# The loads, the residual and the norm around the dense layer of a two-layer decoder step, rearranged

## The chip, the cores and the metric

The kernel runs on one core of one Trainium2 chip. The metric is the device time of one execution in microseconds. All data are float32; the large products are done in three matmuls on high and low parts, as told below.

## What is computed

One inference step of two layers for 256 prompt tokens and 64 sample tokens (8 sequences of 8), 1024 wide. Each layer has a conditioning vector (one for the prompt, one for each sample sequence) that a large matrix turns into six shifts, scales and gates. What matters of the reference:

```python
def adaln_params(c, w, b):
    mod = jax.nn.silu(c) @ w + b                 # w: 1024 x 6144
    return jnp.split(mod[:, None, :], 6, axis=-1)

def modulate(x, g, shift, scale):
    return rmsnorm(x, g) * (1 + scale) + shift

def run_layer(l, x, c, buf, pos, chunk):
    sh1, sc1, gt1, sh2, sc2, gt2 = adaln_params(c, ada_w[l], ada_b[l])
    h = modulate(x, norm1_g[l], sh1, sc1)
    z = h @ w_in[l]                              # 1024 x 1536
    ...
    x = x + gt1 * mix
    h = modulate(x, norm2_g[l], sh2, sc2)
    if l % 2 == 0:
        f = swiglu(h, ffn_w1[l // 2], ffn_w3[l // 2], ffn_w2[l // 2])
    else:
        f = moe_swiglu(h, router_w[l // 2], moe_w1[l // 2], moe_w3[l // 2], moe_w2[l // 2])
    x = x + gt2 * f
    return x, new_buf, v
```

Layer 0 ends with the dense SwiGLU (hidden width 3584), layer 1 with eight experts of the same width, two of which each token takes.

## The kernel before

**Layout.** The activations lie transposed: `x`, `hf` (the normed activations) and their two parts `h_hi` and `h_lo` have 128 features on the partitions, eight such groups (index k), and 320 tokens along the free dimension. ScalarE and VectorE treat the groups in four pairs. PSUM is `ps`, eight banks of 512 columns.

**Weight blocks.** A weight is cut into blocks of 512 x 512, 1 MB each, that pass through a ring `raw` of RAW = 6 slots. SyncE loads them in the one order that `PARTS` (L93) lists; block u takes slot u % 6, and `load` (L436) waits until block u - 6 has been used. A block of a product is *split*: ScalarE copies it to the rounded `w_hi` (`hi`, L703; `hi_to(s)` catches up to split block s), VectorE subtracts and gets `w_lo` (`lo`, L1053), and its slot is free when that is done (`lo_ready`). TensorE then does three matmuls for each piece: hi x hi, hi x lo, lo x hi (`up`, L1900; `project_in`, L1736). There are SPL = 3 places for split blocks, so the high part of block s waits until TensorE has used block s - 3.

**Conditioning.** `ada_w` goes through the same ring in *units* of 128 rows x 2048 columns, 1 MB each, that are not split: TensorE multiplies the raw unit by 32 columns of the conditioning vectors (`ada`, L1654; 4 matmuls of two passes each), and its slot is free when that is done (`plain_used`). Eight units make a *group*. ScalarE then copies the sums to `modrow` (`ada_rows`, L732), TensorE turns them (`ada_tr`, L1670), and VectorE adds the bias and writes `mod` (`ada_add`, L1103). Group `NEXT` (4) holds the first two chunks of layer 1's conditioning, group `SELF_A[1]` (5) the middle two, `SELF_B[1]` (6) the last two.

**Order of the work.** Each engine runs its own list, written out by hand and tied to the others by semaphores. Layer 0: input projection, mixer, output projection (`project_out`), norm, dense layer. Then layer 1: norm, input projection, mixer, output projection, router and experts. Groups of conditioning units are set between these.

*The gap ahead of the dense layer.* Behind the output projection VectorE adds the gated result to `x` pair by pair (`residual`, L1290), ScalarE squares the pairs, TensorE sums the squares (`sum_squares`, L1679), ScalarE takes the root, VectorE the reciprocal (`norm_rstd`). Then for each pair VectorE scales (`scale_pair`, L1151), ScalarE applies gain and shift (`norm_affine`, L772), ScalarE copies to `h_hi`, VectorE subtracts to `h_lo` (`lo_pair`, L1162). In `norm_affine` the copy of pair b stands behind the affine of pair b + 1. TensorE does all eight units of group `NEXT` behind the sum of squares (L1897) and then the blocks of the dense layer (L1928): block 0 and 1 are w1, 2 and 3 are w3, each of 48 matmuls.

*The gap behind the dense layer.* The product with w2 is accumulated over seven steps in `facc` (SBUF) by `ffn_add` (L1341). Behind the last step's two blocks VectorE adds both halves to `facc` (L1374, L1386) and does the residual from there:

```python
        ffn_add(0, s1 + 37, 14)
        ve.wait_ge(f_add, 15)
        for k in range(0, KB, 2):
            residual(0, 5 * KD, k, facc[:, k:k + 2, :])
        lo_to(S_IN[1] + 1)
```

`lo_to(S_IN[1] + 1)` and `lo_to(S_IN[1] + 2)` (L1378, L1391) split the first two blocks of layer 1's input projection there. TensorE sums the squares, does the eight units of group `SELF_A[1]` (L1972) and then the projection's six blocks. Between these stand the units of group `SELF_B[1]`, two ahead of each block from the third on, and the pooling products, which wait for VectorE's `pooled` (L1229).

Of the kernel before, what the change touches and what calls it, by code (L numbers as in the profile page):

```python
# [30 lines left out]
P = 128  # L31
# [48 lines left out]
def mixer_parts(l):  # L80
# [5 lines left out]
    if l == 0:  # L86
# [7 lines left out]
         [("ada", 4), ("ffn", 0, 2), ("ada", 4), ("ffn", 0, N_FFN - 2), ("in", 1, 2),  # L94
          ("ada", 8)] + mixer_parts(1)[3:])
# [51 lines left out]
def write_program(nc, ctx, d, o):  # L147
# [287 lines left out]
    def _(sp):  # L435
# [51 lines left out]
        load_ada(NEXT, 0, 4)  # L487

        w = (d['ffn_w1'][0], d['ffn_w3'][0], d['ffn_w2'][0])
        for j, src in enumerate(step_units(*w, 0)):  # L490
            if j == 2:
                load_ada(NEXT, 4, 8)
            load(U_OF_SPLIT[S_FFN + j], src)
# [8 lines left out]
        load_in(1, 0)  # L502
        load_in(1, 1)
        load_ada(SELF_A[1], 0, 8)
# [194 lines left out]
    def _(act):  # L699
# [58 lines left out]
        def norm_std(l, which):  # L758
            n = 2 * l + which
            for k in range(0, KD, 2):  # L760
# [5 lines left out]
                if n == 2 and k == 4:  # L766
                    hi_to(S_IN[1] + 2)
# [4 lines left out]
        def norm_affine(l, which):  # L772
            n = 2 * l + which
            for b in range(KD // 2 + 1):
                if b < KD // 2:
                    act.wait_ge(scaled, 4 * n + b + 1)
                    for k in (2 * b, 2 * b + 1):
                        a.activation(hf[:, k, 0:NP_TOK], hf[:, k, 0:NP_TOK], ACT.Identity,
                                     scale=gain[:, l, which, k, 0:1],
                                     bias=mod[:, l, 3 * KD * which + k, 0:1]).then_inc(affine, 1)  # L780
                if n == 1 and b == 2:
                    ada_rows(NEXT)
                if b >= 1 and n < 3:
                    act.wait_ge(affine, 8 * n + 2 * b)
                    a.activation(h_hi[:, 2 * b - 2:2 * b, 0:T], hf[:, 2 * b - 2:2 * b, :], ACT.Copy).then_inc(hhi, 1)
                if n == 2 and b == 3:
                    ada_rows(SELF_A[1])
# [22 lines left out]
        def project_in(l):  # L810
            s = S_IN[l]
            hi_to(s + 3)
# [87 lines left out]
        s0 = S_FFN  # L900
        hi_to(s0 + 4)
# [140 lines left out]
    def _(ve):  # L1042
# [146 lines left out]
        def project_in(l):  # L1189
            s = S_IN[l]  # L1190
            if l == 0:
                lo_to(s + 2)
                weights_in(0)
            lo_to(s + 3)
            if l:
                ada_add(SELF_A[1])
# [92 lines left out]

        def residual(l, mod_chunk, k, src):  # L1290
# [83 lines left out]
        ffn_add(0, s1 + 37, 14)  # L1374
        ve.wait_ge(f_add, 15)
        for k in range(0, KB, 2):
            residual(0, 5 * KD, k, facc[:, k:k + 2, :])
        lo_to(S_IN[1] + 1)  # L1378
        ve.wait_ge(f_add, 15)
        for k in range(KB, KD, 2):  # L1380
# [4 lines left out]
            half = facc[:, k:k + 2, :]  # L1385
# [738 lines left out]
```

## Time and profile before

| | |
|---|---|
| median of 3 runs | 1594.52 us (1593.87 to 1595.95) |
| profiled execution | 1594.57 us, of which the span 1592.9 us |
| mean granted TensorE clock | 0.978 |
| busy share of the span | TensorE 97%, VectorE 74%, ScalarE 59%, GpSimd 5% |
| HBM traffic | 309 GB/s over the span |

The span is the time from the first to the last instruction of one execution. A busy TensorE is not TensorE at its peak, as the ends of pipelined matmuls are modelled. A wait is put down to the semaphore that came last. Times in the rows count from the start of the span. The gap ahead of the dense layer lies at 155 to 175 us, the one behind it at 472 to 490 us; the experts run from about 640 us to the end.

### The profile page before, as it was taken

To read this page: it belongs to the slowest core of one execution; us is meant where nothing else is said; L and a number is where in the kernel's file an instruction comes from. 1 tells how busy PE (TensorE), PEld (TensorE's weight loads), DVE (VectorE), ACT (ScalarE), POOL (GpSimd) and SP (SyncE) were. 2 spreads that over 40 slices of the span, in tenths; PEclk is the share of its full clock that TensorE was granted. 3 is DMA by queue.
4 is the path that set the end of the run, shared out by engine and by line. 5 is a ranking of instruction groups with operands and counts; after the bars stand their busy time and mean duration, and the time that the engine had idled before them with its cause. 6 is when DMAs were issued, how large, how long until landed. Compare 5 with 4: busy or idle time off the path is not lost.

```text
span 1592.9 us, 21808 instructions
## 1 busy us (share of the span) xinstructions
PE 1540.5 (97%) x8061; PEld 1302.0 (82%) x8061; DVE 1181.2 (74%) x956; ACT 945.7 (59%) x721; POOL 74.0 (5%) x115
## 2 busy tenths in 40 slices
PE   6899899999999997999999999999999999999997
PEld 3669699999996796888888888888888888888885
DVE  3465544444465657888888888898898888889997
ACT  3343433333333534777777777777777777777774
POOL 4100000000001001000000000000000000001001
PEclk9999899999999987999999999999999999999999
DMA  9975954444438574999999999999999999999993
GB/s 342 377 255 203 363 181 157 153 137 157 143 121 319 200 246 144 364 380 362 406 376 367 397 375 371 396 377 368 398 375 363 406 368 376 396 372 376 392 388 132
DMA packets 234538, 493.00 MB, mean 309 GB/s; under 512 B 10219, under 2 KB 16235, under 8 KB 229370
## 3 DMA queue, kind: packets, MB, share of 16 engines
q1 hardware_dynamic: 226086, 472.82, 80.7%
q0 software_dynamic: 6112, 19.10, 3.3%
q10 hardware_dynamic: 2308, 0.64, 0.2%
q8 instruction: 21, 0.34, 0.1%
q14 instruction: 11, 0.09, 0.0%
HBM read 482.39 MB, written 10.36 MB: 309 GB/s over the span
## 4 chain that ended last, share of the span: by engine, by line
PE 91%; DMA 4%; DVE 3%; ACT 1%; issue 0%; SPq 0%; DVEq 0%
PE ps L1644 20%; PE ps L1646 20%; PE ps L1645 20%; PE ps L1908 4%; PE ps L1910 4%; PE ps L1909 4%; DMA raw<-in_ada_w 3%; PE ps L1920 2%; PE ps L1918 2%; PE ps L1919 2%; PE ps L2061 2%; PE ps L1666 2%; PE ps L1869 1%; PE ps L1870 1%; PE ps L1871 1%; PE ps L1795 1%
## 5 line engine op out<-in xcount | busy, mean ns | idle before, releaser
L1061 DVE TENSOR_TENSOR w_lo<-raw,w_hi 128x2048 fp32r<-128x2048 f32 x366 | 835.1, 2290 | 176.8 <-ACT w_hi L715 175.6
L715 ACT ACTIVATE w_hi<-raw 128x2048 fp32r<-128x2048 f32 x366 | 701.8, 1918 | 261.7 <-PE ps L1646 163.8
L1644 PE MATMUL ps<-w_hi,split 128*128 128x512 f32 x1392 | 549.4, 395 | 1.7 <-DVE sp_ L1100 1.7
L1646 PE MATMUL ps<-w_hi,split 128*128 128x512 f32 x1392 | 543.0, 390 | 0.0
L1645 PE MATMUL ps<-w_lo,split 128*128 128x512 f32 x1392 | 542.5, 390 | 0.0
L1644 PEld LDWEIGHTS ps<-w_hi,split 128*128 128x128 f32 x1392 | 262.0, 188 | 57.6 <-DVE w_lo L1061 3.0
L1646 PEld LDWEIGHTS ps<-w_hi,split 128*128 128x128 f32 x1392 | 261.7, 188 | 55.3
L1645 PEld LDWEIGHTS ps<-w_lo,split 128*128 128x128 f32 x1392 | 262.1, 188 | 52.4
L1908 PE MATMUL ps<-split,w_hi 128*128 128x320 f32 x448 | 139.2, 311 | 0.0
L1909 PE MATMUL ps<-split,w_hi 128*128 128x320 f32 x448 | 138.9, 310 | 0.0
L1910 PE MATMUL ps<-split,w_lo 128*128 128x320 f32 x448 | 138.8, 310 | 0.0
L1056 DVE TENSOR_TENSOR w_lo<-raw,w_hi 128x2048 fp32r<-128x2048 f32 x32 | 73.8, 2308 | 67.5 <-ACT w_hi L709 67.4
L709 ACT ACTIVATE w_hi<-raw 128x2048 fp32r<-128x2048 f32 x32 | 61.1, 1911 | 47.5 <-PE ps L1910 17.8
L1908 PEld LDWEIGHTS ps<-split,w_hi 128*128 128x128 f32 x448 | 84.5, 189 | 1.7 <-issue 1.7
L1909 PEld LDWEIGHTS ps<-split,w_hi 128*128 128x128 f32 x448 | 84.5, 189 | 0.0
L1910 PEld LDWEIGHTS ps<-split,w_lo 128*128 128x128 f32 x448 | 84.5, 189 | 0.0
L987 ACT ACTIVATE split<-ps 128x512 fp32r<-128x512 f32 x56 | 33.5, 599 | 63.4 <-PE ps L2061 63.4
L1666 PE MATMUL ps<-raw,cT 128*32 128x512 f32 x384 | 53.3, 666 | 15.7 <-DMA raw<-in_ada_w 15.7
L1918 PE MATMUL ps<-split,w_hi 128*128 128x320 f32 x208 | 64.3, 309 | 0.0
L1919 PE MATMUL ps<-split,w_hi 128*128 128x320 f32 x208 | 64.3, 309 | 0.0
L1920 PE MATMUL ps<-split,w_lo 128*128 128x320 f32 x208 | 64.3, 309 | 0.0
L1346 DVE TENSOR_TENSOR plain<-plain,ps 128x1280 f32<-128x1280 f32 x13 | 19.3, 1488 | 38.5 <-PE ps L1920 38.5
(342 smaller groups left out, 1312.7 us busy)
## 6 DMA issues: line engine op xcount, KB each, us to landing
raw<-in_moe_w SPq DMA_DIRECT2D x336, 1024.0 KB, 7.4
raw<-in_ffn_w SPq DMA_DIRECT2D x42, 1024.0 KB, 5.0
raw<-in_ada_w SPq DMA_DIRECT2D x40, 1024.0 KB, 7.8
raw<-in_w_in SPq DMA_DIRECT2D x12, 1024.0 KB, 11.6
raw<-in_ada_w SPq DMA_DIRECT2D x16, 512.0 KB, 10.7
raw<-in_w_out SPq DMA_DIRECT2D x8, 1024.0 KB, 8.8
item_rows<-plain POOLq DMA_DIRECT2D x12, 512.0 KB, 7.5
plain<-in_x_prompt SPq DMA_DIRECT2D x2, 512.0 KB, 3.7
```

What stands on the lines that cost most here:

```text
L715: a.activation(w_hi[:, (s0 + j) % SPL], raw[:, (u0 + j) % RAW], ACT.Copy).then_inc(hi_ready, 1)
L1061: v.tensor_tensor(w_lo[:, (s0 + j) % SPL], raw[:, (u0 + j) % RAW], w_hi[:, (s0 + j) % SPL].bitcast(F32), ALU.subtract).then_inc(lo_ready, 1)
L1644: t_.matmul(out, a_hi, b_hi, start=first_, stop=False)
L1645: t_.matmul(out, a_hi, b_lo, start=False, stop=False)
L1646: return t_.matmul(out, a_lo, b_hi, start=False, stop=last_)
L1666: ins = t_.matmul(ps[QROWS * j:QROWS * (j + 1), ROW_BANK[g], :], cT[:, k, :], raw[:, u % RAW, j, :], start=(i == 0), stop=(i == n_units - 1))
L1908: t_.matmul(out, wh[:, k, mc], h_hi[:, kk, 0:T], start=(kk == 0), stop=False)
L1909: t_.matmul(out, wh[:, k, mc], h_lo[:, kk, 0:T], start=False, stop=False)
L1910: ins = t_.matmul(out, wl[:, k, mc], h_hi[:, kk, 0:T], start=False, stop=(kk == KD - 1))
L1918: t_.matmul(out, wh[:, k, mc], gh[:, k, :], start=(k == 0), stop=False)
L1919: t_.matmul(out, wh[:, k, mc], gl[:, k, :], start=False, stop=False)
L1920: ins = t_.matmul(out, wl[:, k, mc], gh[:, k, :], start=False, stop=(k == KB - 1))
```

## The change

1. *Ring order* (`PARTS`, SyncE's list). Ahead of the dense layer: the first two dense blocks come first, then all eight units of group `NEXT`, then the other dense blocks. Ahead of layer 1's input projection: block 0, six units of `SELF_A[1]`, block 1, the last two units.
2. *TensorE's list.* Six units in each gap; units 6 and 7 stand behind the first block of the dense layer and of the projection. The transposes of group `NEXT` move into the middle of dense block 1.
3. *ScalarE's list.* `norm_affine` copies each pair right behind its affine. `ada_rows(NEXT)` moves behind the norm, and `ada_rows(SELF_A[1])` behind it too, with the high part of the projection's block 1 ahead of it.
4. *VectorE's list.* The last step of w2 is not added to `facc`. Behind the step before it, `residual_part` adds the gated `facc` to `x` for all four pairs, without raising `x_new`; then `residual` adds the gated last step out of PSUM. The splits of the projection's blocks 0 and 1 move behind the residual and behind the norm.

What is computed stays the same; the sum of w2's last step and the rest is formed in `x`.

The diff, without its context:

```diff
@@ PARTS
 PARTS = ([("ada", 4), ("in", 0, 1), ("ada", 4)] + mixer_parts(0)[1:] +
-         [("ada", 4), ("ffn", 0, 2), ("ada", 4), ("ffn", 0, N_FFN - 2), ("in", 1, 2),
-          ("ada", 8)] + mixer_parts(1)[3:])
+         [("ffn", 0, 2), ("ada", 8), ("ffn", 0, N_FFN - 2), ("in", 1, 1), ("ada", 6), ("in", 1, 1),
+          ("ada", 2)] + mixer_parts(1)[3:])
@@ SyncE
         load_mixer(0)
-        load_ada(NEXT, 0, 4)
...
             if j == 2:
-                load_ada(NEXT, 4, 8)
+                load_ada(NEXT, 0, 8)
...
         load_in(1, 0)
+        load_ada(SELF_A[1], 0, 6)
         load_in(1, 1)
-        load_ada(SELF_A[1], 0, 8)
+        load_ada(SELF_A[1], 6, 8)
@@ ScalarE, norm_std
-                if n == 2 and k == 4:
-                    hi_to(S_IN[1] + 2)
@@ ScalarE, norm_affine
-            for b in range(KD // 2 + 1):
-                if b < KD // 2:
-                    act.wait_ge(scaled, 4 * n + b + 1)
-                    for k in (2 * b, 2 * b + 1):
-                        a.activation(hf[:, k, 0:NP_TOK], hf[:, k, 0:NP_TOK], ACT.Identity,
-                                     scale=gain[:, l, which, k, 0:1],
-                                     bias=mod[:, l, 3 * KD * which + k, 0:1]).then_inc(affine, 1)
-                if n == 1 and b == 2:
-                    ada_rows(NEXT)
-                if b >= 1 and n < 3:
-                    act.wait_ge(affine, 8 * n + 2 * b)
-                    a.activation(h_hi[:, 2 * b - 2:2 * b, 0:T], hf[:, 2 * b - 2:2 * b, :], ACT.Copy).then_inc(hhi, 1)
-                if n == 2 and b == 3:
-                    ada_rows(SELF_A[1])
+            for b in range(KD // 2):
+                act.wait_ge(scaled, 4 * n + b + 1)
+                for k in (2 * b, 2 * b + 1):
+                    a.activation(hf[:, k, 0:NP_TOK], hf[:, k, 0:NP_TOK], ACT.Identity,
+                                 scale=gain[:, l, which, k, 0:1],
+                                 bias=mod[:, l, 3 * KD * which + k, 0:1]).then_inc(affine, 1)
+                act.wait_ge(affine, 8 * n + 2 * b + 2)
+                a.activation(h_hi[:, 2 * b:2 * b + 2, 0:T], hf[:, 2 * b:2 * b + 2, :], ACT.Copy).then_inc(hhi, 1)
@@ ScalarE, project_in
+            if l:
+                hi_to(s + 2)
+                ada_rows(SELF_A[1])
             hi_to(s + 3)
@@ ScalarE, dense layer
         s0 = S_FFN
+        ada_rows(NEXT)
         hi_to(s0 + 4)
@@ VectorE, project_in
+            if l:
+                lo_to(s + 2)
+                ada_add(SELF_A[1])
             lo_to(s + 3)
-            if l:
-                ada_add(SELF_A[1])
@@ VectorE
+        def residual_part(l, mod_chunk, k, src):
+            gt = mod[:, l, mod_chunk + k:mod_chunk + k + 2, :]
+            for q in range(2):
+                v.scalar_tensor_tensor(out=x[:, k + q, 0:NP_TOK], in0=src[:, q, 0:NP_TOK], scalar=gt[:, q, 0:1],
+                                       in1=x[:, k + q, 0:NP_TOK], op0=ALU.mult, op1=ALU.add)
+            step(v.tensor_tensor(smp[:].rearrange("p k (b t) -> p k b t", t=TS),
+                                 src[:, :, NP_TOK:T].rearrange("p k (b t) -> p k b t", t=TS),
+                                 gt[:, :, 1:ROWS].unsqueeze(3).to_broadcast([P, 2, NSEQ, TS]), ALU.mult))
+            step(v.tensor_tensor(x[:, k:k + 2, NP_TOK:T], x[:, k:k + 2, NP_TOK:T], smp[:], ALU.add))
@@ VectorE, end of the dense layer
-        ffn_add(0, s1 + 37, 14)
-        ve.wait_ge(f_add, 15)
+        ve.wait_ge(f_add, 14)
+        for k in range(0, KD, 2):
+            residual_part(0, 5 * KD, k, facc[:, k:k + 2, :])
+        ve.wait_ge(split_used, s1 + 37)
         for k in range(0, KB, 2):
-            residual(0, 5 * KD, k, facc[:, k:k + 2, :])
-        lo_to(S_IN[1] + 1)
-        ve.wait_ge(f_add, 15)
+            residual(0, 5 * KD, k, ps[:, k:k + 2, :])
         for k in range(KB, KD, 2):
...
-            half = facc[:, k:k + 2, :]
-            v.tensor_tensor(half, half, ps[:, k:k + 2, 0:T], ALU.add).then_inc(f_add, 1)
-            ve.wait_ge(f_add, 16 + (k - KB) // 2)
-            residual(0, 5 * KD, k, half)
-        lo_to(S_IN[1] + 2)
+            residual(0, 5 * KD, k, ps[:, k:k + 2, :])
+        lo_to(S_IN[1] + 1)
@@ TensorE, project_in, ahead of a block
+                    if l and j == 1:
+                        ada(SELF_A[1], 6, 8)
@@ TensorE
-        ada(NEXT, 0, 8)
+        ada(NEXT, 0, 6)
...
-        def up(wh, wl, r, bank0, fresh=False):
+        def up(wh, wl, r, bank0, fresh=False, turn=None):
             for k in range(KB):
+                if turn is not None and k == 2:
+                    ada_tr(turn)
...
-            up(*unit(S_FFN + j), j % 2, 4 * (j // 2), j < 2)
-            if j == 0:
-                ada_tr(NEXT)
+            if j == 1:
+                ada(NEXT, 6, 8)
+            up(*unit(S_FFN + j), j % 2, 4 * (j // 2), j < 2, NEXT if j == 1 else None)
...
         sum_squares(8, 0, KD, 0)
-        ada(SELF_A[1], 0, 8)
+        ada(SELF_A[1], 0, 6)
```

How instructions move on three queues. The first is SyncE's, from the last loads of layer 0's output projection (`in_w_out`) on, before:

```order
L442 DMA raw<-in_ada_w 128x2048 x2
L442 DMA raw<-in_w_out 128x4x512 x2
L442 DMA raw<-in_ada_w 128x2048 x4
L442 DMA raw<-in_ffn_w 128x4x512 x2
L442 DMA raw<-in_ada_w 128x2048 x4
L442 DMA raw<-in_ffn_w 128x4x512 x2
```

and after:

```order
L442 DMA raw<-in_ada_w 128x2048 x2
L442 DMA raw<-in_w_out 128x4x512 x2
L442 DMA raw<-in_ffn_w 128x4x512 x2
L442 DMA raw<-in_ada_w 128x2048 x8
L442 DMA raw<-in_ffn_w 128x4x512 x2
```

The first two dense blocks (`in_ffn_w`) moved ahead of all eight conditioning units (`in_ada_w`).

The second is ScalarE's in the gap ahead of the dense layer: the root (L741), the affines (`hf<-hf,mod,gain`), the copies to `h_hi` (`split<-hf`), `ada_rows` (`modrow`), and the high parts of dense blocks 2 and 3 (`w_hi`). Before:

```order
L741 ACTIVATE rstd<-ps,eps 128x320
L778 ACTIVATE hf<-hf,mod,gain 128x256 x4
L785 ACTIVATE split<-hf 128x640
L778 ACTIVATE hf<-hf,mod,gain 128x256 x2
L737 ACTIVATE modrow<-ps 128x512
L785 ACTIVATE split<-hf 128x640
L778 ACTIVATE hf<-hf,mod,gain 128x256 x2
L785 ACTIVATE split<-hf 128x640 x2
L709 ACTIVATE w_hi<-raw 128x2048 x2
```

and after:

```order
L741 ACTIVATE rstd<-ps,eps 128x320
L775 ACTIVATE hf<-hf,mod,gain 128x256 x2
L779 ACTIVATE split<-hf 128x640
L775 ACTIVATE hf<-hf,mod,gain 128x256 x2
L779 ACTIVATE split<-hf 128x640
L775 ACTIVATE hf<-hf,mod,gain 128x256 x2
L779 ACTIVATE split<-hf 128x640
L775 ACTIVATE hf<-hf,mod,gain 128x256 x2
L779 ACTIVATE split<-hf 128x640
L737 ACTIVATE modrow<-ps 128x512
L709 ACTIVATE w_hi<-raw 128x2048 x2
```

The first copy moved ahead of the second affine, and `modrow` from between the pairs to behind the last copy.

The third is VectorE's behind the dense layer: the adds to `facc` (`plain<-plain,ps`), the residual (the rows on `x` and `smp`), and the split of a projection block (`w_lo`). Before, from the last two adds on:

```order
L1346 TENSOR_TENSOR plain<-plain,ps 128x1280 x2
L1294 SCALAR_TENSOR_TENSOR x<-plain,mod,x 128x256 x2
L1298 TENSOR_TENSOR smp<-plain,mod 128x128
L1301 TENSOR_TENSOR x<-x,smp 128x2x64
L1294 SCALAR_TENSOR_TENSOR x<-plain,mod,x 128x256 x2
L1298 TENSOR_TENSOR smp<-plain,mod 128x128
L1301 TENSOR_TENSOR x<-x,smp 128x2x64
L1056 TENSOR_TENSOR w_lo<-raw,w_hi 128x2048
L1386 TENSOR_TENSOR plain<-plain,ps 128x640
L1294 SCALAR_TENSOR_TENSOR x<-plain,mod,x 128x256 x2
```

and after, from the last of four pairs of `residual_part` to the third pair out of PSUM:

```order
L1291 SCALAR_TENSOR_TENSOR x<-plain,mod,x 128x256 x2
L1293 TENSOR_TENSOR smp<-plain,mod 128x128
L1296 TENSOR_TENSOR x<-x,smp 128x2x64
L1302 SCALAR_TENSOR_TENSOR x<-ps,mod,x 128x256 x2
L1306 TENSOR_TENSOR smp<-ps,mod 128x128
L1309 TENSOR_TENSOR x<-x,smp 128x2x64
L1302 SCALAR_TENSOR_TENSOR x<-ps,mod,x 128x256 x2
L1306 TENSOR_TENSOR smp<-ps,mod 128x128
L1309 TENSOR_TENSOR x<-x,smp 128x2x64
L1302 SCALAR_TENSOR_TENSOR x<-ps,mod,x 128x256 x2
L1306 TENSOR_TENSOR smp<-ps,mod 128x128
L1309 TENSOR_TENSOR x<-x,smp 128x2x64
```

The adds of the last step are gone, the residual stands twice (from `facc` and from PSUM), and the split of the projection's first block moved behind the fourth pair.

## Rows read from the trace of the kernel before

**Rows 1.** The page: the chain that ended last, by engine.

```profile
PE 91%; DMA 4%; DVE 3%; ACT 1%; issue 0%; SPq 0%; DVEq 0%
```

**Rows 2.** The expert stage: busy time by engine; TensorE's costliest weight loads there.

```profile
640.00:1560.00 920.00, 920.00 (x4194) 761.02 (x4193) 817.62 (x456) 692.05 (x463) 19.20 (x27) 1.00 1.02 380
L1644 PEld LDWEIGHTS ps<-w_hi,split 128*128 128x128 f32 x1323 | 248.4, 188 | 52.2 <-DVE w_lo L1061 3.0
```

**Rows 3.** TensorE in time, first gap: start, duration, line, operation, [idle before, releaser].

```profile
155.00 4.47 PE L1683 MATMUL ps<-hf,ones 128*128 128x320 f32 x16
159.40 3.64 PE L1666 MATMUL ps<-raw,cT 128*32 128x512 f32 x32
165.47 1.07 PE L1666 MATMUL ps<-raw,cT 128*32 128x512 f32 x8 [2.42 <-DMA raw<-in_ada_w]
...
172.87 1.93 PE L1666 MATMUL ps<-raw,cT 128*32 128x512 f32 x8 [0.49 <-DMA raw<-in_ada_w]
```

**Rows 4.** VectorE in time, first gap.

```profile
150.78 2.29 DVE L1056 TENSOR_TENSOR w_lo<-raw,w_hi 128x2048 fp32r<-128x2048 f32 x1
...
166.91 0.82 DVE L1166 TENSOR_TENSOR split<-hf,split 128x640 fp32r<-128x640 f32 x1 [1.78 <-ACT split L785]
...
204.71 1.49 DVE L1334 TENSOR_TENSOR plain<-plain,ps 128x1280 f32<-128x1280 f32 x1 [2.74 <-PE ps L1910]
```

**Rows 5.** SyncE's queue in time, first gap.

```profile
124.60 16.00 SPq L442 DMA_DIRECT2D raw<-in_ffn_w  x2
160.53 2.90 SPq L442 DMA_DIRECT2D raw<-in_ada_w  x4
```

**Rows 6.** TensorE in time, second gap.

```profile
472.03 2.31 PE L1683 MATMUL ps<-hf,ones 128*128 128x320 f32 x8
...
478.09 4.50 PE L1666 MATMUL ps<-raw,cT 128*32 128x512 f32 x40
...
488.00 1.93 PE L1666 MATMUL ps<-raw,cT 128*32 128x512 f32 x8 [1.38 <-DMA raw<-in_ada_w]
```

**Rows 7.** VectorE in time, second gap.

```profile
468.04 0.87 DVE L1294 SCALAR_TENSOR_TENSOR x<-plain,mod,x 128x256 f32<-128x256 f32 x2
...
469.36 2.28 DVE L1056 TENSOR_TENSOR w_lo<-raw,w_hi 128x2048 fp32r<-128x2048 f32 x1
...
475.70 0.29 DVE L1301 TENSOR_TENSOR x<-x,smp 128x128 f32<-128x128 f32 x1
...
485.59 0.83 DVE L1166 TENSOR_TENSOR split<-hf,split 128x640 fp32r<-128x640 f32 x1 [1.78 <-ACT split L785]
```

**Rows 8.** ScalarE in time, first gap and the dense layer's start.

```profile
163.77 1.09 ACT L778 ACTIVATE hf<-hf,mod,gain 128x256 f32<-128x256 f32 x2 [3.73 <-DVE hf L1160]
...
166.16 0.72 ACT L785 ACTIVATE split<-hf 128x640 fp32r<-128x640 f32 x1
169.16 1.09 ACT L778 ACTIVATE hf<-hf,mod,gain 128x256 f32<-128x256 f32 x2 [2.28 <-DVE hf L1160]
...
190.63 1.24 ACT L893 ACTIVATE plain<-ps 128x1280 f32<-128x1280 f32 x1 [4.20 <-PE ps L1910]
...
197.73 1.92 ACT L709 ACTIVATE w_hi<-raw 128x2048 fp32r<-128x2048 f32 x1 [4.06 <-PE ps L1910]
```

**Rows 9.** VectorE's residual by form, 140 to 480 us: minimum, median, maximum ns; first, last.

```profile
L1294 DVE SCALAR_TENSOR_TENSOR x<-ps,mod,x x8: 474/476/484, 148.2 to 155.6; 128x256 f32<-128x256 f32 x8
L1294 DVE SCALAR_TENSOR_TENSOR x<-plain,mod,x x8: 478/479/485, 466.7 to 475.0; 128x256 f32<-128x256 f32 x8
```

**Rows 10.** ScalarE in time, second gap and the projection.

```profile
482.45 1.09 ACT L778 ACTIVATE hf<-hf,mod,gain 128x256 f32<-128x256 f32 x2 [3.73 <-DVE hf L1160]
...
505.25 1.02 ACT L815 ACTIVATE pp<-ps 128x1024 f32<-128x1024 f32 x1 [7.66 <-PE ps L1797]
```

**Rows 11.** Windows as in rows 2: busy by engine, then granted clock, DMA share, GB/s.

```profile
167.00:177.00 10.00, 8.00 (x32) 2.87 (x33) 2.94 (x6) 2.31 (x4) 0.00 (x0) 0.50 1.02 415
...
517.00:521.00 4.00, 2.84 (x18) 2.29 (x15) 1.39 (x10) 1.36 (x3) 0.00 (x0) 1.00 0.86 299
```

## The prediction

> **What bounds the kernel now.** First the page's chain of waits [rows 1]: TensorE is 91% of it, so what leaves TensorE's queue ahead of some point brings all that follows forward. Whether the long tail takes such a shift is read from the expert stage [rows 2]: TensorE is busy for 920 of 920 us there, and its weight loads waited 3.0 us in all for a split of VectorE. That stage has a length of its own and starts where the work before it ends. What is left are the stretches in which TensorE stands. Two lie around the dense layer, and the change works on both.
>
> The first gap, TensorE [rows 3]. The sum of squares ends at 159.5 (155.00 + 4.47). Four conditioning units follow at once, 32 passes in 3.64 us, 0.91 us a unit. The other four begin one by one from 165.47 to 172.87, each behind a wait for its transfer, 2.47 us apart, and the first dense block only behind the last, at 174.8 (172.87 + 1.93). The data were there earlier: the low part of the first pair of activations was done at 167.73 (166.91 + 0.82) [rows 4]. So the order of loads, and no arithmetic, holds 7.1 us. Why the four are late stands in SyncE's queue [rows 5]: two dense blocks went out from 124.60 to 140.6, and the last four units only from 160.53, just behind the use of the first units, whose ring slots they take. The first of them was usable 4.9 us later.
>
> The second gap reads the same way [rows 6]: five units in 4.50 us from 478.09, then three that wait for transfers, the last from 488.00 to 489.93, and the input projection of layer 1 behind it, though its first pair was ready at 486.4 (485.59 + 0.83) [rows 7]. Here the sum of squares waits too, for x: it starts at 472.03, when w2's last block is done, but VectorE had put a weight split of 2.28 us between its pairs (469.36) and ends the last pair at 475.99, so the sum ends only at 478.1, where the units begin: 6.1 us for what took 4.5 in gap 1.
>
> **First gap, part by part.** (1) Ring: the two dense blocks take the first two units' places in SyncE's queue and go out before 124.6; units 2 and 3 go where the blocks stood (124.6, 140.2), units 0 and 1 before. Unit 5, the last of the six, takes the slot of dense block 1 and waits for its split: 150.78 + 2.29 = 153.1 [rows 4]. At 4.9 us it is usable at 158.0, before the sum of squares ends; unit 4 earlier. Units 6 and 7 go out when units 0 and 1 are used, 160.5 and 161.4, and are there by 165.4 and 167.9. (2) TensorE: six units from 159.5 end at 164.9. (3) ScalarE copies each pair right behind its affine: the first affine ends at 164.86 [rows 8], the copy takes 0.72, VectorE's low part 0.82 and each hand-over some hundredths, so the first pair is ready at 166.5. Each pair behind it costs VectorE the scaling (1.43, from the low part's end at 167.73 to the affine at 169.16 [rows 4, 8]) and a low part, 2.2 us, so they follow at 168.7, 170.9 and 173.1 at the latest. (4) The dense layer starts at 166.5. A block of 48 matmuls takes 197.73 - 190.63 = 7.1 us [rows 8], so block 0 reaches the second pair at 170.0 and meets no late one. Four blocks (28.4), units 6 and 7 set between block 0 and 1 (1.8) and the transposes (0.4) end at 197.1. Now they end at 204.7, where VectorE's product starts [rows 4]. **Gain 7.6 us.** Cover for what moves behind: ScalarE's high part of block 2 now waits until units 6 and 7 are used (175.4); with 1.92 for it and 2.29 for each low part, blocks 2 and 3 are split at 179.6 and 182.5 or up to a us later for the small work between. TensorE wants them at 182.8 and 190. Were that cover gone, the delay would be those us alone. SyncE stops for all eight units before its loop; that point stays at 175, and the loads behind it are wanted from 184 on.
>
> **Second gap, part by part.** (5) Residual in two parts. w2's last block starts at 472.1 - 7.1 = 465.0, the one before it at 457.9. VectorE's add behind that start takes 1.5 (the same size as the product of rows 4), so the four pairs out of the sum in SBUF, 1.36 each (468.04 to 469.36 [rows 7], 0.04 for the added wait), run from 459.5 to 465.0 while TensorE works. Out of PSUM follow two pairs, the third when half of the last block is done (468.6), the fourth from 472.2 to 473.6. The adds to the sum behind 465 and the split between are gone. TensorE's sum has no late pair and takes 4.3 to 4.5 as in gap 1: it ends at 476.4, not 478.1.
>
> Reading PSUM in place of SBUF is the step that could cost: the rows show 476 ns out of PSUM and 479 ns out of SBUF [rows 9], so I take nothing. The Trainium skill, VectorE: DVE Perf Modes, section on the TRN2 errata, gives a VectorE operation with a PSUM source 62 cycles more than one with SBUF sources; by that the last pair, with three such operations, would come 0.2 us later (an estimate at the page's 0.96 GHz), still before TensorE wants it. The rows do not show that difference, and the sum is the same by either.
>
> (6) Five units take slots that dense blocks free; the sixth takes that of the projection's block 0, whose split moves behind the residual (473.6 + 2.3 = 475.9). At 4.9 us it is usable at 480.8, wanted at 476.4 + 5 x 0.9 = 480.9. The six end at 481.9. (7) From the end of the sum to the first affine it takes 482.45 - 478.1 = 4.3 us [rows 6, 10]: affine at 480.7, first pair ready at 483.5 as in (3). Block 0 runs to 490.6, units 6 and 7 to 492.4. (8) Block 1 is the new risk. Its load waits until unit 0 is used (477.3) and stands next in line behind the sixth unit: usable at 483.3. Its high part now comes behind the whole norm on ScalarE, whose fourth copy ends at 489.0, so high part 490.9, low part 493.2. TensorE stands 0.8 us there and ends block 1 with the transposes at 493.2 + 7.5 = 500.7; now it ends at 505.2, where ScalarE's copy starts [rows 10]. That is 4.5. (9) SyncE waits for that split until 493.2 before it issues two units and the fourth block. By 2.45 us a transfer the six outstanding from 478 end at 495, and these three follow without a hole: 502.6, wanted by ScalarE at 502.4. I leave 0.2 us: **gain 4.3 us.**
>
> **Sum.** 7.6 + 4.3 = 11.9 us off the profiled execution's 1594.57, which stands 0.05 above the median of the three runs: **1582.7 us.** For the clock I take nothing. It was at half from 167 to 177 [rows 11], where single units came between stops, and the last unit of gap 2 took 1.93 in place of 0.9. After the change TensorE stands once for 1.6 us in each gap, between dense work; in the four us around 518 it stood for 1.16 and the clock stayed full [rows 11]. No row has a stop of just that length, so it is bounded: no loss at one end, at the other what the half level took in gap 1, 2.2 us into the dense work, or 1.1 us a gap.
>
> **Rivals.** (A) The clock falls all the same in one gap or both: gain 9.7 or 10.8, or 9 with a stop that grows, 1583.8 to 1585.6. For it: it fell in both gaps before. Chance 0.13. (B) Block 1 of the projection comes late. If the six transfers outstanding from 478 shared the bandwidth, it would be there with the last at 495, split at 499.4, block 1 would end at 506.9, the second gap would lose 1.7 and 5.9 remain: 1588.7. Against it: four units with dense loads behind them became usable one by one, 2.47 us apart [rows 3]. Smaller forms, a few us late, are likelier. Chance 0.08. (C) Nothing arrives at the end, as the experts go at the pace of their transfers (DMA share 1.02 in their stage [rows 2]): 1594.6. Against it the 3.0 us of waiting in 920. Chance 0.03. (D) Slower: the half level holds through the first dense blocks, as units 6 and 7 cut them and a block may start in a stop. Half speed doubles the 7.1 us of a block, so the gain is gone after 1.7 blocks; over three blocks it takes 21.3: 1604.0. Against it: the rows show 2.2 us. Chance 0.03. That the change does not do what it says I exclude: the order of the instructions shows each move.
>
> **Numbers.** Forecast 0.70 (gain 10.5 to 13.5, own range 1581.0 to 1584.1), A 0.13, B 0.08, C 0.03, D 0.03, and 0.03 for a wait that I do not see, gain 2 to 6. The range goes down to 1580.5, in case each stop is a us shorter, and up to 1588.5, over A and the smaller forms of B. A measurement of this kernel can tell 0.2%, 3.2 us. Faster by more: 0.70 + 0.13 + 0.08 + 0.02 = 0.93; within it 0.04; slower 0.03.
>
> **What would show it.** Right: six units in one piece behind each sum of squares, without a wait for a transfer; the first dense matmul near 166.5 and VectorE's first product near 197; in the second gap, counted from the start of its sum, the sum's end after 4.3 us, the projection after 11.4, its block 1 0.8 us behind units 6 and 7; full clock between. Wrong: a wait for DMA before unit 5 or 6, a stop of over 2 us before block 1, half clock behind either stop, or a later stretch that grows by what these two lose.

## The result, and the profile after

The changed kernel takes 1589.42 us, the median of seven runs (1586.36 to 1592.71), against 1593.87 us for seven runs of the kernel before beside them: ratio 0.9968, 95% interval 0.9952 to 0.9983. That is 4.5 us less where 11.9 were forecast, and outside the range. The profiled execution took 1592.71 us, the slowest of the seven (span 1591.0 us); so its trace tells where time goes in a stretch, and its total tells little.

The page's chain is as before [rows 1]:

```profile
PE 90%; DMA 4%; DVE 3%; ACT 1%; issue 1%; SPq 0%; ACTq 0%; DVEq 0%
```

TensorE in time, first gap:

```profile
158.84 4.47 PE L1686 MATMUL ps<-hf,ones 128*128 128x320 f32 x16
163.24 5.36 PE L1669 MATMUL ps<-raw,cT 128*32 128x512 f32 x48
170.47 0.38 PE L1915 MATMUL ps<-split,w_hi 128*128 128x320 f32 x1 [1.88 <-DVE split L1162]
...
177.67 1.92 PE L1669 MATMUL ps<-raw,cT 128*32 128x512 f32 x16
```

ScalarE's SiLU that stood at 190.63 [rows 8]:

```profile
187.29 1.24 ACT L888 ACTIVATE plain<-ps 128x1280 f32<-128x1280 f32 x1 [2.13 <-PE ps L1917]
```

The six units stand in one piece behind the sum of squares, without a wait; in [rows 3] four of eight waited for transfers. The dense layer begins 11.63 us behind the start of the sum (170.47 - 158.84), and the SiLU comes 28.45 us behind it, against 35.63: 7.2 us gained. The whole of it stands 3.8 us late (158.84 against 155.00), which the stage table below takes up.

TensorE in time, second gap and projection:

```profile
468.69 4.47 PE L1686 MATMUL ps<-hf,ones 128*128 128x320 f32 x16
473.09 5.43 PE L1669 MATMUL ps<-raw,cT 128*32 128x512 f32 x48
480.32 0.39 PE L1800 MATMUL ps<-split,w_hi 128*128 128x320 f32 x1 [1.80 <-DVE split L1162]
...
487.53 1.93 PE L1669 MATMUL ps<-raw,cT 128*32 128x512 f32 x16
489.77 0.41 PE L1800 MATMUL ps<-split,w_hi 128*128 128x320 f32 x1 [0.32 <-DVE w_lo L1052]
...
512.38 0.70 PE L1828 MATMUL ps<-plain,mix 128*128 128x256 f32 x2 [2.76 <-DVE plain L1246]
```

ScalarE in the same stretch:

```profile
493.69 1.92 ACT L709 ACTIVATE w_hi<-raw 128x2048 fp32r<-128x2048 f32 x1 [3.58 <-DMA raw<-in_w_in]
497.55 1.02 ACT L810 ACTIVATE pp<-ps 128x1024 f32<-128x1024 f32 x1 [1.94 <-PE ps L1802]
...
501.91 1.92 ACT L709 ACTIVATE w_hi<-raw 128x2048 fp32r<-128x2048 f32 x1 [2.48 <-DMA raw<-in_w_in]
```

VectorE: block 1's low part, then block 3's and the start of the pooling:

```profile
487.42 2.29 DVE L1052 TENSOR_TENSOR w_lo<-raw,w_hi 128x2048 fp32r<-128x2048 f32 x1 [0.98 <-ACT w_hi L709]
...
503.86 2.29 DVE L1052 TENSOR_TENSOR w_lo<-raw,w_hi 128x2048 fp32r<-128x2048 f32 x1 [5.93 <-ACT w_hi L709]
506.07 1.28 DVE L1232 TENSOR_TENSOR plain<-pp 128x1080 f32<-128x1080 f32 x1
```

Down to ScalarE's copy of the pooling input (497.55, in [rows 10] 505.25) the gain holds: from the start of the sum 28.86 us, against 33.22 before. Then the high part of block 3 waits 2.48 us for its transfer, its low part follows, the pooling stands behind that on VectorE, and TensorE waits 2.76 us for the pooling. Before, it waited 1.2 us there:

```profile
518.48 0.70 PE L1823 MATMUL ps<-plain,mix 128*128 128x256 f32 x2 [1.16 <-DVE plain L1249]
```

Behind the stop of 2.76 us the clock falls, as the windows of the changed kernel (busy by engine, granted clock, DMA share, GB/s) show:

```profile
508.00:512.00 4.00, 1.62 (x16) 0.26 (x8) 3.86 (x17) 0.00 (x0) 0.00 (x0) 1.00 0.61 193
512.00:514.00 2.00, 1.62 (x9) 1.52 (x10) 0.33 (x4) 0.53 (x1) 0.00 (x0) 0.90 1.03 434
514.00:517.00 3.00, 3.00 (x10) 2.43 (x10) 0.00 (x0) 2.14 (x3) 0.00 (x0) 0.50 0.98 395
```

SyncE's queue says why block 3 is late:

```profile
472.52 0.33 SPq L442 DMA_DIRECT2D raw<-in_ada_w  x1
474.22 0.38 SPq L442 DMA_DIRECT2D raw<-in_w_in  x1
475.07 2.90 SPq L442 DMA_DIRECT2D raw<-in_ada_w  x4
478.58 0.38 SPq L442 DMA_DIRECT2D raw<-in_w_in  x1
489.74 0.80 SPq L442 DMA_DIRECT2D raw<-in_ada_w  x2
490.58 0.43 SPq L442 DMA_DIRECT2D raw<-in_w_in  x1
```

Block 3 is the last row. It is issued only behind the low part of block 1 (487.42 + 2.29 = 489.71), after two units, and lands 11.3 us later, at 502.

### The profile page after: what moved, and what is told of

Read it like the earlier page. It is cut to its first block, busy times and chain, and to the rows that moved or that the text cites. A ratio compares the mean times of both kernels' runs of the same rounds, so it can differ in the third digit from the quotient of the medians.

```text
span 1591.0 us, 21820 instructions
## 1 busy us (share of the span) xinstructions
PE 1541.1 (97%) x8061; PEld 1306.7 (82%) x8061; DVE 1183.0 (74%) x969; ACT 946.6 (59%) x721; POOL 70.7 (4%) x115
## 4 chain that ended last, share of the span: by engine, by line
PE 90%; DMA 4%; DVE 3%; ACT 1%; issue 1%; SPq 0%; ACTq 0%; DVEq 0%
PE ps L1647 19%; PE ps L1649 19%; PE ps L1648 19%; PE ps L1915 4%; PE ps L1916 4%; PE ps L1917 4%; PE ps L1925 2%; PE ps L1926 2%; PE ps L1927 2%; DMA raw<-in_w_in 2%; PE ps L2068 2%; DMA raw<-in_ada_w 1%; PE ps L1874 1%; PE ps L1669 1%; PE ps L1875 1%; PE ps L1876 1%
## 5 line engine op out<-in xcount | busy, mean ns | idle before, releaser
L1915 PE MATMUL ps<-split,w_hi 128*128 128x320 f32 x448 | 138.7, 310 | 1.9 <-DVE split L1162 1.9
L1916 PE MATMUL ps<-split,w_hi 128*128 128x320 f32 x448 | 138.4, 309 | 0.0
L709 ACT ACTIVATE w_hi<-raw 128x2048 fp32r<-128x2048 f32 x32 | 60.9, 1908 | 51.2 <-PE ps L1917 17.1
L1925 PE MATMUL ps<-split,w_hi 128*128 128x320 f32 x208 | 64.3, 309 | 0.0
L1926 PE MATMUL ps<-split,w_hi 128*128 128x320 f32 x208 | 64.3, 309 | 0.0
L1669 PE MATMUL ps<-raw,cT 128*32 128x512 f32 x384 | 48.3, 623 | 8.8 <-DMA raw<-in_ada_w 8.8
L1800 PE MATMUL ps<-split,w_hi 128*128 128x320 f32 x128 | 41.7, 326 | 3.4 <-DVE split L1162 1.8
```

Source lines behind the costliest of these rows:

```text
L1915: t_.matmul(out, wh[:, k, mc], h_hi[:, kk, 0:T], start=(kk == 0), stop=False)
L1916: t_.matmul(out, wh[:, k, mc], h_lo[:, kk, 0:T], start=False, stop=False)
L1925: t_.matmul(out, wh[:, k, mc], gh[:, k, :], start=(k == 0), stop=False)
L1926: t_.matmul(out, wh[:, k, mc], gl[:, k, :], start=False, stop=False)
```

## The experiments

All kernels' stretches stand in one table, in us, one profiled execution each, between rows that every trace has: (a) from the start to ScalarE's square root behind the sum of layer 0's second norm; (b) from there to the second SiLU; (c) to the square root behind the sum of layer 1's first norm; (d) to the copy of the pooling input; (e) to the second GELU of v; (f) to the end. The last column is the measured ratio to the kernel before, in the runs of the same session.

| kernel | a | b | c | d | e | f | ratio, 95% interval |
|---|---|---|---|---|---|---|---|
| before | 159.51 | 31.12 | 287.56 | 27.06 | 23.70 | 1063.95 | |
| before, again | 161.66 | 29.11 | 287.57 | 27.22 | 23.71 | 1064.03 | 0.9998, 0.9984 to 1.0012 |
| changed | 163.34 | 23.95 | 285.91 | 24.35 | 26.92 | 1066.53 | 0.9968, 0.9952 to 0.9983 |
| changed, again | 164.71 | 25.49 | 285.91 | 24.35 | 24.66 | 1064.28 | 0.9940, 0.9920 to 0.9961 |
| changed, third | 163.83 | 25.51 | 285.91 | 24.35 | 28.03 | 1064.17 | 0.9950, 0.9932 to 0.9968 |
| first gap alone | 164.44 | 25.48 | 287.58 | 26.35 | 23.71 | 1066.04 | 0.9954, 0.9935 to 0.9974 |
| second gap alone | 156.10 | 31.25 | 285.91 | 24.34 | 24.98 | 1065.92 | 1.0001, 0.9987 to 1.0015 |
| split first | 160.85 | 25.50 | 285.91 | 25.50 | 24.79 | 1065.25 | 0.9955, 0.9935 to 0.9975 |
| block 3 ahead | 163.33 | 23.96 | 285.91 | 24.35 | 23.69 | 1066.16 | 0.9946, 0.9927 to 0.9965 |
| fill | 157.62 | 23.96 | 285.91 | 24.36 | 28.52 | 1064.13 | 0.9945, 0.9927 to 0.9963 |
| both | 158.87 | 23.96 | 285.91 | 24.34 | 23.70 | 1065.32 | 0.9934, 0.9915 to 0.9954 |
| pooling first | 159.50 | 23.96 | 285.91 | 24.35 | 22.48 | 1065.30 | 0.9933, 0.9912 to 0.9955 |
| all three | 163.68 | 23.97 | 285.90 | 24.35 | 22.46 | 1064.04 | 0.9922, 0.9904 to 0.9940 |

The change works in (b), (c) and (d); (e) pays. Stretch (c) repeats within 0.02 us; (a) and (f) differ by one to two and a half us between executions of one kernel (f: 1066.53, 1064.28 and 1064.17 for the changed one). Both go with the granted clock. These are the windows of the first 156 us of four kernels: second gap alone and before, again (both with the old order of loads there), then fill and changed, again (both with the new one):

```profile
0.00:156.00 156.00, 136.82 (x822) 100.99 (x822) 82.39 (x152) 61.27 (x73) 29.53 (x61) 0.97 0.80 301
0.00:156.00 156.00, 134.62 (x797) 101.03 (x798) 81.09 (x147) 59.81 (x71) 29.54 (x61) 0.93 0.80 301
0.00:156.00 156.00, 135.69 (x815) 101.54 (x816) 82.34 (x152) 61.22 (x73) 29.46 (x61) 0.97 0.84 314
0.00:156.00 156.00, 133.80 (x776) 97.61 (x777) 77.57 (x144) 59.07 (x70) 29.48 (x61) 0.91 0.82 307
```

Added up over (a), the clock was at half for 10.2, 20.5, 10.2 and 27.3 us of these four, and over all profiles (a) grows with that time under either order: 156.10 and 157.62 us at 10.2, 158.87 to 160.85 at 17.1, 161.66 at 20.5, 163.83 to 164.71 at 27.3. In (f) it was at half for 43 to 44 us where (f) took up to 1064.28, and for 46 to 49 where it took 1065.25 or more. So a total comes from many runs, and the reasons from the stretches.

**The first session: theory T.** It said that the split of the projection's block 0, now behind the residual, frees its ring slot too late and so delays everything behind it. Four kernels ran. The first moves that split:

```diff
         ve.wait_ge(f_add, 14)
+        lo_to(S_IN[1] + 1)
         for k in range(0, KD, 2):
             residual_part(0, 5 * KD, k, facc[:, k:k + 2, :])
...
-        lo_to(S_IN[1] + 1)
         norm(1, 0)
```

> The changed kernel with one move: VectorE makes the low part of the input projection's block 0 (2.29 us) ahead of the four residual pairs out of the running sum, not behind all eight pairs. Theory T (what was lost behind the second gap was lost because that split came late: its ring slot, hence the transfer of unit 5 and all loads behind it, landed 2.5 us later, the pooling waited 2.76 us and the clock fell): ScalarE's high part of block 3 no longer waits for its transfer, the stop before the pooling products is at most 1.2 us, the clock stays full there, the tail starts 3 us earlier than in the changed kernel: 3 us less, some 1586.5. Rival R (the gains of the gaps are cancelled elsewhere, by layer 0 or by the experts): pooling stop may go but the time stays within 1 us of the changed kernel, 1589.

Its ScalarE rows:

```profile
490.91 1.91 ACT L709 ACTIVATE w_hi<-raw 128x2048 fp32r<-128x2048 f32 x1 [0.19 <-DMA raw<-in_w_in]
...
501.62 1.92 ACT L709 ACTIVATE w_hi<-raw 128x2048 fp32r<-128x2048 f32 x1 [1.97 <-DMA raw<-in_w_in]
```

The median is 1589.48 us, and T falls. Block 2 no longer waits (0.19 us, not 3.58), so the queue did move up; but block 3 starts 3.86 us behind the copy (501.62 - 497.76) where the changed kernel has 4.36, and TensorE still waits 2.3 us for the pooling. Counted from the root, SyncE issues block 3 after 17.9 us (490.12 - 472.26), in the changed kernel after 17.4 (490.58 - 473.20): what holds it is the low part of block 1 and the two units ahead of it, not the slot that T named. (Stretch (d) is 1.15 us longer here, as the clock was at half from 480 to 483 us, behind the stop of the second gap.)

The next two take the gaps apart: the edits of one gap as in the diff shown, the other gap as in the kernel before (in the norm's loop, by `if n == 2`).

```diff
+            if n == 2:
...
+                return
             for b in range(KD // 2):
```

> The first gap's edits alone (two dense blocks ahead of the eight units in the ring, six units in the gap, units 6 and 7 behind dense block 0, ScalarE's copies behind each affine in that norm); the second gap as in the kernel before. Theory T: the full 7.2 us of that gap arrive, less up to 1 us at the experts' start: 6 to 7.5 us under the kernel before. Rival R, loads of layer 0 slowed by the new ring order: 3 to 4 us of it are given back ahead of the gap, in the output projection of layer 0, in every run: 3 to 4 us under the kernel before.

> The second gap's edits alone (residual in two parts, six units, block 1 behind units 6 and 7, ScalarE's copies behind each affine in that norm); the first gap as in the kernel before. Theory T: 4.4 us gained to the projection's end and 3.2 lost at the pooling: 0.5 to 1.5 us under the kernel before, with a stop of 2.5 to 3 us ahead of the pooling products. Rival R: 3.5 to 4.5 us under the kernel before.

The first gap alone gives 7.3 us by its ratio (medians 1586.80 and 1594.17; interval 4.1 to 10.4), within the noise as much as the whole change; the second gap alone gives nothing that can be measured (1595.42). Its trace does show the gain, 1.65 us in (c) and some 2.7 in (d), and then a pooling stop of 2.4 us, 1.3 lost in (e), and 2.0 more in (f), which is such a difference between executions. The 3.1 us that (c) to (e) of this one execution keep lie outside the interval of the totals (from 2.1 us faster to 2.4 slower); (e) is longer in other executions, as told below. T's sum is near, its reason is not shown by it.

> The changed kernel as it is, for a second profile and a comparison on the same chip. Theory T: 4 to 5.5 us under the kernel before; the stop of 2.8 us ahead of the pooling products and the half clock behind it are there again; whether layer 0 again ends 3.8 us later than before is open: if it does not, that part is a matter of the single run. Rival R: layer 0 ends 3.8 us later again.

1587.27 us, with a stop of 2.1 us ahead of the pooling where T expected 2.8. Layer 0 ends late again, (a) 164.71 us, as rival R had it; what that is worth is taken up with the kernel before, below. Here the clock stayed full at the pooling, against T, but fell behind the first gap. Its windows, the stop and behind it:

```profile
169.00:172.00 3.00, 1.12 (x13) 0.24 (x6) 2.39 (x5) 2.94 (x6) 0.00 (x0) 1.00 1.02 426
172.00:176.00 4.00, 4.00 (x19) 4.00 (x19) 3.80 (x8) 3.18 (x6) 0.00 (x0) 0.63 1.01 397
```

The stop is the same 1.88 us as in the profile of the first session, where the clock stayed full. Stretch (b) takes 23.95 us in the one case and 25.49 in the other: rival A, 1.5 us, in four of the seven profiles that have the first gap's edits and nothing to fill the stop.

**The second session: theory U.** Two terms are mis-sized: the clock behind the stop, and block 3, which comes behind two units. One kernel loads block 3 ahead of them, one fills the stops with matmuls that nothing reads, one does both.

```diff
-          ("ada", 2)] + mixer_parts(1)[3:])
+          ("ada", 2)] + mixer_parts(1)[3:5] + [("in", 1, 1), ("ada", 2)] + mixer_parts(1)[7:])
...
-                if j > 1:
+                if j > 1 and (l == 0 or j != 3):
                     load_in(l, j)
+                if l == 1 and j == 2:
+                    load_in(l, 3)
```

> The changed kernel with one move in the ring: the input projection's block 3 is loaded ahead of two conditioning units (2 and 3 of the third group of layer 1), not behind them. Theory U (block 3 came late because its load can be issued only behind the low part of block 1 and stood behind two units, 2.5 us each, then): it lands 5 us earlier, ScalarE makes its high part without a wait for DMA, VectorE's pooling begins 2 to 2.5 us earlier, the stop ahead of the pooling products falls from 1.9 to 2.8 us to under 0.6 us, and from ScalarE's copy of the pooling input to the second GELU of v it takes 22.7 to 23.2 us, not 24.7 to 26.9: 1.5 to 3 us less than the changed kernel. Theory S (the two units set the stop, as TensorE uses them ahead of the pooling products): they come later now, a stop for DMA stands in TensorE's queue at the same place, no gain.

ScalarE's row of block 3, then TensorE's first pooling product:

```profile
499.25 1.98 ACT L711 ACTIVATE w_hi<-raw 128x2048 fp32r<-128x2048 f32 x1
```

```profile
510.78 0.70 PE L1830 MATMUL ps<-plain,mix 128*128 128x256 f32 x2 [1.16 <-DVE plain L1248]
```

The wait for DMA is gone, (e) is 23.69 us, and the clock stays full. So what (e) lost comes back when the transfer is in time. The expected size was missed: 22.7 to 23.2 us forgot that a stop of 1.16 us was there before the change too; the kernel that removes it comes below. The total does not show the gain: 1586.92 us, ratio 0.9946, where the changed kernel has 0.9940 and 0.9950 in two other sessions, and 1.5 to 3 us less were expected.

The kernel with the filler:

```diff
+        def fill(n):
+            for _ in range(n):
+                t_.matmul(ps[:, 6, 0:P], ones[:], ident[:], start=True, stop=True)
...
         ada(NEXT, 0, 6)
+        fill(7)
...
         ada(SELF_A[1], 0, 6)
+        fill(7)
```

> The changed kernel with seven matmuls of 128 columns that nothing reads (some 1.5 us) behind the six units of each gap, in the stop of 1.8 us. Theory U (in gap 1 the clock falls behind the stop in most executions and costs 1.6 us; in gap 2 in some): the clock stays full through both gaps in every profile, and from the end of the sum of squares to the first SiLU of layer 0 it takes 23.9 to 24.2 us, not 25.5: 1.5 to 2 us less than the changed kernel. Rival (the clock falls for the stretch before the stop, not for it): half clock behind the gap as before, time as the changed kernel or 0.2 us more.

Its windows over the first gap:

```profile
162.00:165.00 3.00, 2.88 (x26) 1.92 (x17) 2.39 (x5) 2.94 (x6) 0.00 (x0) 1.00 1.00 418
165.00:169.00 4.00, 4.00 (x29) 4.00 (x29) 3.71 (x8) 3.19 (x6) 0.00 (x0) 1.00 1.03 402
```

(b) is 23.96 us here and in the two later kernels with the filler: three of three at full clock, against three of seven without it. That fits U but is no proof by itself: at three in seven, three of three would come by chance with 0.08 (an estimate, (3/7) cubed). The pooling stop, left alone here, is 3.0 us, and (e) is 28.52. The total, 1585.85 us and 0.9945, can't be told from that of the changed kernel; 1.5 to 2 us less were expected.

> Both: block 3 ahead of the two units, and the seven matmuls in each gap. Theory U: 3 to 4.5 us less than the changed kernel, some 10 us under the kernel before. Rival (what is gained here is lost behind it, in layer 1 or at the experts): within 1.5 us of the changed kernel.

1583.63 us, 3.6 to 5.8 under the three medians of the changed kernel, which stem from other sessions; U expected 3 to 4.5. By its ratio it is 10.5 us under the kernel before.

> The kernel before as it is, for its second profile. Theory U (layer 0 takes some us more or less from one execution to the next, whatever the kernel): the ratio is 1 within 0.2%, and the sum of squares of layer 0's second norm starts anywhere from 151 to 160 us. Rival (the new ring order delays layer 0's output projection by 3 to 5 us): it starts at 155 or earlier, while the runs with the new order start at 156 to 160.

The ratio is 0.9998, and layer 0 takes 161.66 us to the mark of (a), more than four kernels with the new order (157.62, 158.87, 159.50, 160.85). The sum starts at 157.15 there, so the rival's bound is broken: (a) runs from 156.10 to 161.66 us with the old order and from 157.62 to 164.71 with the new, and goes with the clock, as the windows above show.

**The third session.** The pooling can go ahead of block 3's low part, since TensorE uses the pooling products first:

```diff
+            if l:
+                pooled(l)
             lo_to(s + 4)
-            pooled(l)
+            if l == 0:
+                pooled(l)
```

> The changed kernel with VectorE's pooling of layer 1 moved ahead of the low part of the projection's block 3 (the ring as in the changed kernel). Theory U (the pooling products wait only because that low part, late by its transfer, stands ahead of the pooling in VectorE's queue): the pooling begins some 4 us earlier, the stop ahead of the pooling products is gone, block 3 is split while TensorE works on the products or before, and from ScalarE's copy of the pooling input to the second GELU of v it takes 22.5 to 23 us, not 24.7 to 28.5, though ScalarE waits for block 3's transfer as before: 2 to 3 us less than the changed kernel. Rival (the late transfer itself sets the time): the stop moves to block 3's first matmul, 2 us or more there, no gain.

```profile
495.64 1.28 DVE L1235 TENSOR_TENSOR plain<-pp 128x1080 f32<-128x1080 f32 x1 [1.40 <-ACT hf L815]
496.96 4.24 DVE L1235 TENSOR_TENSOR plain<-plain 128x804 f32<-128x804 f32 x3
...
504.13 2.28 DVE L1052 TENSOR_TENSOR w_lo<-raw,w_hi 128x2048 fp32r<-128x2048 f32 x1
```

These are its VectorE rows; of TensorE:

```profile
505.73 0.70 PE L1831 MATMUL ps<-plain,mix 128*128 128x256 f32 x2
...
507.71 0.47 PE L1650 MATMUL ps<-w_hi,split 128*128 128x512 f32 x1
```

Neither row has a stop. ScalarE waits for block 3's transfer as long as in the changed kernel (1.97 us, 3.85 behind the copy), and it no longer costs anything: (e) is 22.48 us. That separates the late transfer from the queue behind it: what cost time was the place of the low part ahead of the pooling. The median is 1583.55 us, 4.3 under the changed kernel of the same session (1587.83), where 2 to 3 were expected; the intervals of the two ratios overlap.

> All three: the matmuls in the two stops, block 3 ahead of the two units, the pooling ahead of block 3's low part. Theory U: as the second and third removed the same stop, some 1.2 us less than with the first two (1583.6): 1582.5, 11 to 13 us under the kernel before. Rival: the same as the first two within 0.5 us, since a later wait takes the 1.2 us.

1583.01 us (1580.06 to 1586.11), 0.9922 of the kernel before, the fastest of all. From the kernel with the first two, (e) falls by 1.24 us, as expected; the medians differ by 0.6, which these runs can't tell from nothing.

> The changed kernel as it is, for a third profile on the chip of the other two. Theory U: 6 to 8 us under the kernel before as the mean of the sessions; gap 1 takes either 23.9 or 25.5 us from the end of the sum of squares to the first SiLU; the pooling stop is 1.9 to 3.0 us, and with over 2.5 us the clock falls behind it. Rival (the stop and the clock were a matter of single executions): a stop of 1.2 us, as in the kernel before.

1587.83 us. TensorE's pooling product and the windows behind it:

```profile
514.08 1.22 PE L1828 MATMUL ps<-plain,mix 128*128 128x256 f32 x2 [2.41 <-DVE plain L1246]
```

```profile
514.00:517.00 3.00, 2.92 (x9) 2.57 (x10) 0.02 (x1) 0.59 (x2) 0.00 (x0) 0.50 1.01 426
517.00:520.00 3.00, 3.00 (x9) 2.43 (x9) 0.00 (x0) 2.25 (x3) 0.00 (x0) 0.50 0.99 382
```

Here a stop of 2.4 us was followed by half clock; in two other kernels with 2.3 and 2.4 us it was not ((e) 24.79 and 24.98). So the bound of 2.5 us that was expected does not part the two outcomes.

## Why the prediction was wrong

Steps (1) to (3) held: six units in one piece, the dense layer 11.6 us behind the start of the sum (11.5 forecast). Step (4) came near in these two profiles: 7.2 us, forecast 7.6. A part of that was chance, as the profile of the kernel before, from which both are counted, had the clock at half from 167 to 177 us. In the second profile of the kernel before, it stayed full there. The last of the eight units took 1.07 us in place of 1.93, and (b) was 2.0 us shorter:

```profile
174.97 1.07 PE L1666 MATMUL ps<-raw,cT 128*32 128x512 f32 x8 [1.40 <-DMA raw<-in_ada_w]
```

**The term on the clock was mis-sized**: nothing taken, bound 1.1 us a gap. The stop was 1.88 us, forecast 1.6, and behind it half clock costs 1.5 us in four of seven. By the means of (b), 30.5 us (31.12, 29.11, 31.25) and 24.8, the first gap gives 5.7 us. Of the 1.9 us that lack, 0.4 are between 7.6 and 7.2, 0.6 lie in the kernel before, whose profile was slower than its mean, and 0.9 in the clock behind the stop. Rival A had that last mechanism, with a chance of 0.13.

Steps (5) to (8) held. The residual hid under w2's last block; (c) falls by 1.65 us. Block 1 waited 0.32 us (0.8 forecast). The gain up to the copy is 4.4 us (4.5 forecast); 0.7 of it is again a stretch at half clock in the profile before, as (d) is 26.35 us in the first gap alone, where the clock was full. The price of PSUM as source can be read in the same rows now, by form with minimum, median and maximum:

```profile
L1302 DVE SCALAR_TENSOR_TENSOR x<-ps,mod,x x8: 474/476/485, 462.1 to 469.3; 128x256 f32<-128x256 f32 x8
```

476 ns, the same as in [rows 9], so by this form nothing was due, as the sum had it.

**Step (9) failed.** It let the three transfers behind the low part of block 1 follow without a hole, 2.45 us each, so that block 3 would be wanted 0.2 us before it was there. It was there 2.48 us late. Counted from the start of the sum, block 2, the last of the six outstanding, was used at 25.0 us (493.69 - 468.69) where the six were to end at 22.9 (495 - 472.1), and 1.5 us of that lie between the first two landings, as the last section tells; from there to block 3 it took 8.2 us (501.91 - 493.69) where three transfers of 2.45 make 7.4. The run with block 0's split first shows that repairing the one end does not help: the issue behind block 1 then sets the landing. The sign that the prediction named for this, a later stretch that grows, is (e). And the step stopped at ScalarE. It did not follow the 4.2 us of high and low part into VectorE's queue, where the pooling stood behind them, nor what a longer stop does to the clock. In the six profiles with the second gap's edits and neither cure, (e) takes 24.66 to 28.52 us, 26.3 in the mean, against 23.7: 2.6 us lost, not 0.2. With the clock full it is 1.1 us (24.66, 24.79, 24.98), with half clock behind the stop 3.2 to 4.8 (26.92, 28.03, 28.52). So the second gap keeps 1.8 of 4.4 us (1.6 by the mean of (d) before, 26.9).

Sum of the stretches: 5.7 + 1.8 = 7.5 us, against 11.9 forecast. The three sessions measured 4.5, 6.9 and 7.6 us as differences of medians, and 5.1, 9.6 and 8.0 by the ratios, which are not quotients of the medians. The first comparison is the lowest of them; its interval reaches from 2.7 to 7.7 us. What remains between 7.5 and 4.5 was not traced to a stretch; it lies within that interval.

What stays open is whether the new ring order costs something in layer 0 in the mean. (a) averages 162.0 us in ten profiles with it and 159.1 in three without. At a like time at half clock (10.2 us) the two orders differ by 1.5 us (157.62 and 156.10); not shown is whether the new order makes the clock fall more there (21.5 us at half in the mean, against 14.8 in the three). The kernel with all three repairs bounds the cost: its stretches (b) to (e) give 6.5 + 1.7 + 2.8 + 1.2 = 12.2 us, and 12.4 were measured, interval 9.6 to 15.3; so there is no sign of a loss, and little room for one over 2.6 us.

## What to carry to other kernels

A transfer that is called late by 0.2 us has to be followed through every queue that it enters: who splits it, what stands behind the split, who waits for that. By (e), a queue in the order of use (22.48 us) cured more than an earlier transfer (23.69). And a stop that is made shorter is still a stop: when a kernel's clock can fall behind it, price both outcomes, and take profiles of several executions before a difference of a few us is read from one of each.

## What the runs showed of the hardware

The same stop of 1.88 us, ahead of the same dense work, was followed by full clock in one execution, and in another by half clock for a part of the next 4 us (mean granted clock 0.63). The Trainium skill, TensorE: Matmul & The Clock Gate, Part 1, says that one and the same kernel measures 6, 11 or 14 matmuls at the low clock, counted from its start. In the middle of this one it varies likewise: (b) of the changed kernel is 23.95, 25.49 and 25.51 us.

VectorE's three adds of the pooling took 4.24 us while GpSimd worked on its windows beside them, and 2.2 us where GpSimd had ended first. GpSimd's own three took 2.12 us in the second case (the changed kernel) and 3.16 in the first (the pooling moved forward):

```profile
498.23 3.16 POOL L621 TENSOR_TENSOR plain<-plain 128x480 f32<-128x480 f32 x3
```

The Trainium skill, SBUF — State Buffer, section on who interferes with whom, says that these two engines share a pair of ports; the longer times on both sides agree. Moving the pooling forward pays for that and still takes 1.2 us less in (e) than block 3 ahead alone. And transfers of 1 MB in one queue do not end at an even pace: of the changed kernel's first two behind a stretch without transfers, issued at 472.52 and 474.22, the first landed 4.9 us behind its issue and the second 7.1, so 3.9 us passed between them where 2.45 had been reckoned.
